# Gate and up weights of an expert stored side by side and loaded as one, and six expert buffers in place of five and a half, in a two-layer mixture-of-experts step

## The chip, the cores and the metric

One Trainium2 chip, one of its cores. The metric is the device time of one execution in microseconds (us); the kernel before was run three times, and the median of the three is its time.

## What is computed

Two groups of 128 tokens (a prompt and a sample, 256 tokens of width 1024) run through two layers. A layer modulates and normalises the tokens, mixes them with three kinds of attention, projects out, and then adds a mixture of experts. All data are 32-bit floats. Cut to what matters here, a layer's second half is

```
scores = sigmoid(x @ router_w)                    # 64 experts, 256 tokens
top 6 experts of each token, by groups            # gates = normalised scores * 2.5
routed = sum over a token's 6 experts of gate * ((silu(x @ w_gate[e]) * (x @ w_up[e])) @ w_down[e])
shared = (silu(x @ sh_w_gate) * (x @ sh_w_up)) @ sh_w_down
x = x + gate2 * (routed + shared)
```

`w_gate[e]` and `w_up[e]` are 1024 x 256, `w_down[e]` is 256 x 1024: 1 MB each, 3 MB for an expert, 64 experts in each of the two layers.

## The kernel before

TensorE holds tokens as weights of the array and streams the expert's matrices past them. Experts are sorted by how many tokens chose them, and worked off in rounds. Round 0 and round 1 take two fixed experts each (the fourth of them is loaded after the others). Then come ten turns (`TURNS`). A turn has a quad round (four experts with up to 32 tokens each, side by side in the array) and a pair round (two experts with up to 64 tokens each). That makes 22 rounds in a layer (`ROUNDS`). In the source, `m` is the turn and `r0` the number of rounds of the layers before.

`expert_round` is one round on TensorE: wait for the gate matrices and multiply (`gate_done`), wait for the up matrices and multiply (`up_done`), then gather tokens of the next round, scatter the results of the round before, wait for ScalarE and VectorE to form silu(gate) * up, turn it, wait for the down matrices, multiply (`down_done`). In the last pair round the scatter of the round before stands partly between gate and up. The shared expert's up part is worked in turn 1 (`UP_TURN`), its down part in turn 2 (`DOWN_TURN`).

All weights come over one queue, that of SyncE (SP), which runs its instructions in order: a wait for a buffer to come free holds every load behind it. Every matrix is loaded by itself, 128 rows (one for each partition) of 8 KB. There are these buffers in a turn:

- `gu[0..2]` for gate and up of the quad's first three experts, `dn[0..2]` for their downs. The layer's own order of the four places of `gu` stands in `expert_slot`.
- The fourth expert of the quad: gate in half of `gu[3]`, up in `fourth_up` (in the arena), because the other half of `gu[3]` holds the shared expert's up weights until turn 1; down in `fourth_dn`.
- The pair's first expert: gate in `fifth_gate` (half of `xh`, the tile of the normalised tokens, whose other half `hT` the shared expert reads until turn 1), up in `fifth_up`, down in `fifth_dn`.
- The pair's second expert has no buffer of its own. It uses `gu[0]` and `dn[0]` after the quad's first expert, and the next quad's first expert uses them after it.

`turn_loads` issues the loads of a turn: the pair's second expert as the quad is done with its gate, its up and its down; the next quad's experts 1 to 3; then, as the pair is done, the next quad's first expert, the downs, and the next pair's first expert. Which expert comes next is read from a table in memory (`expert_in`). After the last turn the pair's second expert is loaded as the last quad is done with `gu[0]`. In layer 1 the first three weights of the layer wait for `up_done` of the last quad of layer 0, the fourth for that of the last pair.

Of the kernel before, what the change touches and what calls it, by code (L numbers as in the profile page):

```python
# [29 lines left out]
P = 128  # L30
D = 1024
NC_ = D // P
# [176 lines left out]
def trunk(nc, t, out):  # L209
    ctx = ExitStack()  # L210
    with ctx:
# [150 lines left out]
        fifth_gate = xh[:, 0].rearrange("p c t -> p (c t)")  # L362
        fifth_up, fourth_up = carve(NC_ * FF), carve(NC_ * FF)
# [32 lines left out]
        def bc(ap, axis, n):  # L396
# [11 lines left out]
            quad_gate_in quad_up_in quad_dn_in pair_gate_in pair_up_in pair_dn_in  # L408
# [45 lines left out]
        for l in range(DEPTH):  # L454
            for n in range(starts[l], ends[l]):
                slot = item_slot[items[n]]
                cum[slot] += 32 if items[n][0] in ("shared", "mla") else 16
                loaded_at[items[n]] = cum[slot]
            for j in range(RING - 1):
                cum[expert_slot[l][j]] += 32  # L460
            fixed_at.append([cum[expert_slot[l][j]] for j in range(RING - 1)])
# [113 lines left out]
        def over_loads(sp, l):  # L575
            o = ov[l]
            with sp.If(over_flag(sp, l) > 0):
# [4 lines left out]
                with sp.Fori(0, E) as e:  # L582
# [3 lines left out]
                    for half, name in enumerate(("gate", "up")):  # L586
                        sp.dma_start(gu[:, expert_slot[l][1], half * NC_ * FF:(half + 1) * NC_ * FF],
                                     t[f"exp_w_{name}"][l, bass.ds(x, 1)].rearrange("e (p c) n -> (e p) (c n)", c=NC_)
                                     ).then_inc(o["w"], 16)
# [12 lines left out]
        def _(sp):  # L602
            def gate_or_up(l, x, half):
                return t[f"exp_w_{('gate', 'up')[half]}"][l, bass.ds(x, 1)].rearrange("e (p c) n -> (e p) (c n)", c=NC_)
# [4 lines left out]
            def gu_block(j, l, half):  # L609

                if j == RING:
                    return (fifth_gate, fifth_up)[half]
                if j == RING - 1 and half == 1:
                    return fourth_up
                return gu[:, expert_slot[l][j], half * NC_ * FF:(half + 1) * NC_ * FF]

            def dn_block(j):
                return (dn[:, j] if j < RING - 1 else (fourth_dn, fifth_dn)[j - RING + 1]).rearrange("p j n -> p (j n)")

            def load_fixed(j, l):  # L620
                slot = expert_slot[l][j]
                for half in range(2):
                    sp.dma_start(gu_block(j, l, half), gate_or_up(l, j, half)).then_inc(gu_loaded[slot], 16)

            def load_fixed_dn(j, l):
                sp.dma_start(dn_block(j if j < RING - 1 else RING), down(l, j)).then_inc(S["fixed_dn_in"], 16)

            def load_quad(j, l, x, part):
                if part == 2:
                    sp.dma_start(dn_block(j), down(l, x)).then_inc(S["quad_dn_in"], 16)  # L630
                else:
                    sp.dma_start(gu_block(j, l, part), gate_or_up(l, x, part)
                                 ).then_inc(S["quad_up_in" if part else "quad_gate_in"], 16)

            def load_pair(j, l, x, part):
                if part == 2:
                    sp.dma_start(dn_block(j), down(l, x)).then_inc(S["pair_dn_in"], 16)
                else:
                    sp.dma_start(gu_block(j, l, part), gate_or_up(l, x, part)
                                 ).then_inc(S["pair_up_in" if part else "pair_gate_in"], 16)  # L640
# [3 lines left out]
            for l in range(DEPTH):  # L644

                for n in range(starts[l], ends[l]):
# [7 lines left out]
                    elif l > 0:  # L654

                        sp.wait_ge(S["up_done"], ROUNDS * l - (1 if n - starts[l] < 3 else 0))
# [26 lines left out]
                    else:  # L683
# [4 lines left out]
                        if l > 0:  # L688
                            sp.wait_ge(S["sh_down"], l)
# [4 lines left out]
                for j in range(RING - 1):  # L694
                    sp.wait_ge(S["weights_used"], ends[l] - RING + j + 1)
                    load_fixed(j, l)
                    if j == 1:
                        load_fixed_dn(0, l)
                        load_fixed_dn(1, l)
                    if j == 2:  # L700
                        load_fixed_dn(2, l)
# [3 lines left out]
                for half in range(2):  # L705
                    sp.dma_start(gu_block(RING, l, half), gate_or_up(l, FIXED - 1, half)).then_inc(S["last_fixed_in"], 16)
                load_fixed_dn(FIXED - 1, l)
# [6 lines left out]
                load_quad(3, l, x3, 1)  # L714
                load_quad(3, l, x3, 2)
                sp.wait_ge(S["sh_gate"], l + 1)
                load_quad(3, l, x3, 0)
# [7 lines left out]
                sp.wait_ge(used[0], r0 + 2)  # L725
                load_quad(2, l, xs[2], 0)
                load_pair(RING, l, xf, 0)
                sp.wait_ge(used[1], r0 + 2)
                load_quad(2, l, xs[2], 1)
                load_pair(RING, l, xf, 1)  # L730
                sp.wait_ge(used[2], r0 + 2)
                load_quad(2, l, xs[2], 2)
                load_pair(RING, l, xf, 2)

                def turn_loads(m, at, last=False):


                    xl = expert_in(sp, l, at(pair_at(0) + 1))
                    xs = [expert_in(sp, l, at(quad_at(1) + j)) for j in range(4)]
                    xf = expert_in(sp, l, at(pair_at(1)))  # L740

                    for part in range(2):
# [1638 lines left out]
```

## Time and profile before

| | us |
|---|---|
| three runs | 1337.1, 1334.53, 1336.39 |
| median | 1336.39 |
| span of the profiled execution, first to last instruction | 1333.9 |
| TensorE busy in the span | 1227.3 (92%) |
| VectorE, ScalarE busy | 280.3, 239.2 |

The profiled execution has no time beside its span; the median of the three runs is 2.5 us above it. Read from HBM in the span: 493.60 MB, on average 372 GB/s with what was written. The page's slices are 33.3 us each; its chain of work that ended last lies to 67% on TensorE and to 25% on transfers. Core 0 is the only core, and its mean granted TensorE clock was 0.968 of full speed.

### The profile page before, as it was taken

The page shows a single profiled execution, that of the slowest core. Times are in us where ns is not written, and L with a number is a line of the kernel's source. Part 1 is how long each engine was busy: PE and PEld are TensorE (multiplying, and loading weights), DVE is VectorE, ACT ScalarE, POOL GpSimd, SP SyncE. Part 2 cuts the span into 40 slices and gives each one's busy share as a digit, 9 for nine tenths or more (in the row PEclk, how much of TensorE's full clock was granted, in tenths as well). Part 3 has the DMA queues.
Part 4 walks back from the last instruction along what each step waited for, and adds up shares of the span by engine and source line. Part 5 has one row for each costly group of instructions (what it writes and reads, how often), then busy time and mean ns, then how long its engine had stood idle before and what let it go on. Part 6 is the DMA issues. An engine that isn't in the chain of part 4 may idle for free.

```text
span 1333.9 us, 22736 instructions
## 1 busy us (share of the span) xinstructions
PE 1227.3 (92%) x9596; PEld 836.7 (63%) x9596; DVE 280.3 (21%) x720; ACT 239.2 (18%) x533; POOL 2.8 (0%) x13
## 2 busy tenths in 40 slices
PE   6999999999998889888999999999999889888986
PEld 4566687667765556556665668776767566556554
DVE  1352362111111010101034425411111010101012
ACT  2363131110011001000134431411010001010102
POOL 0000000000000000000000000000000000000000
PEclk9999999999999999889999999999999899889988
DMA  9878849999999999999956663999999999999992
GB/s 384 344 315 336 354 193 421 415 421 420 422 419 422 422 422 421 422 423 420 398 206 263 243 239 147 418 421 420 421 421 420 420 423 421 421 423 422 421 421 106
DMA packets 80657, 496.58 MB, mean 372 GB/s; under 512 B 10576, under 2 KB 12880, under 8 KB 24784
## 3 DMA queue, kind: packets, MB, share of 16 engines
q1 hardware_dynamic: 76528, 493.63, 90.2%
q10 hardware_dynamic: 4064, 2.00, 0.5%
q8 instruction: 51, 0.84, 0.2%
q14 instruction: 14, 0.11, 0.0%
HBM read 493.60 MB, written 2.00 MB: 372 GB/s over the span
## 4 chain that ended last, share of the span: by engine, by line
PE 67%; DMA 25%; DVE 3%; SPq 2%; issue 1%; ACT 1%; DVEq 0%; ACTq 0%
DMA dn<-in_exp_w_down 19%; PE PS L2206 15%; PE PS L2242 13%; PE PS L2133 8%; PE PS L2140 7%; PE PS L1710 7%; PE PS L2042 4%; DMA gu<-in_exp_w_gate 4%; PE PS L1652 2%; PE PS L1620 2%; PE PS L2091 1%; DMA gu<-in_w_ada_first 1%; PE PS L2182 1%; SPq L573 1%; PE PS L1941 1%
## 5 line engine op out<-in xcount | busy, mean ns | idle before, releaser
L2206 PE MATMUL PS<-gu,arena 128*32 128x256 f32 (+1 forms) x3072 | 316.8, 381 | 0.0
L2242 PE MATMUL PS<-arena 128*64 128x512 f32 (+1 forms) x336 | 180.5, 688 | 63.3 <-DMA dn<-in_exp_w_down 61.7
L2206 PEld LDWEIGHTS PS<-gu,arena 128*32 128x32 f32 (+1 forms) x3072 | 184.1, 118 | 79.2 <-issue 18.3
L2242 PE MATMUL PS<-dn,arena 128*32 128x512 f32 (+1 forms) x688 | 188.2, 641 | 0.0
L2133 PE MATMUL PS<-arena 128*128 128x128 f32 x1408 | 176.3, 278 | 0.5 <-ACT arena L1042 0.5
L2133 PEld LDWEIGHTS PS<-arena 128*128 128x128 f32 x1408 | 164.0, 192 | 17.8 <-issue 16.7
L2140 PE MATMUL PS<-arena 128*128 128x256 f32 x704 | 160.2, 380 | 1.4 <-ACT arena L1025 1.4
L2206 PE MATMUL PS<-arena 128*64 128x256 f32 (+1 forms) x672 | 152.0, 379 | 0.0
L2140 PEld LDWEIGHTS PS<-arena 128*128 128x128 f32 x704 | 130.2, 190 | 20.5 <-ACT arena L1025 3.2
L1531 DVE TENSOR_TENSOR arena<-arena,PS 128x256 f32<-128x256 f32 x44 | 18.5, 421 | 563.9 <-ACT arena L1038 563.9
L1025 ACT ACTIVATE arena<-PS 128x512 f32<-128x512 f32 x88 | 52.5, 597 | 462.9 <-PE PS L2242 462.9
L2242 PEld LDWEIGHTS PS<-arena 128*64 128x64 f32 (+1 forms) x336 | 44.8, 144 | 119.3 <-issue 116.6
L2206 PE MATMUL PS<-xh,arena 128*64 128x256 f32 x352 | 83.8, 393 | 14.8 <-DMA gu<-in_exp_w_gate 14.6
L2206 PEld LDWEIGHTS PS<-arena 128*64 128x64 f32 (+1 forms) x672 | 83.2, 124 | 21.6 <-issue 0.7
L2206 PEld LDWEIGHTS PS<-xh,arena 128*64 128x64 f32 x352 | 48.1, 141 | 52.2 <-DMA gu<-in_exp_w_gate 17.2
L2242 PEld LDWEIGHTS PS<-dn,arena 128*32 128x32 f32 (+1 forms) x688 | 48.7, 128 | 45.6 <-issue 42.8
L1525 DVE COPY arena<-PS 128x512 f32<-128x512 f32 x44 | 30.4, 691 | 210.2 <-PE PS L1620 210.2
L1038 ACT ACTIVATE arena<-PS 128x256 f32<-128x256 f32 x44 | 16.9, 383 | 308.0 <-PE PS L2206 308.0
L1710 PE MATMUL PS<-gu,xh 128*128 128x512 f32 (+1 forms) x160 | 51.7, 478 | 0.0
L1710 PE MATMUL PS<-xh,gu 128*128 128x256 f32 x192 | 43.7, 384 | 1.8 <-DVE xh L1136 1.8
L1710 PEld LDWEIGHTS PS<-xh,gu 128*128 128x128 f32 x192 | 35.6, 190 | 11.4 <-issue 6.7
L1710 PEld LDWEIGHTS PS<-gu,xh 128*128 128x128 f32 x160 | 26.7, 190 | 21.8 <-issue 21.3
(264 smaller groups left out, 1021.8 us busy)
## 6 DMA issues: line engine op xcount, KB each, us to landing
gu<-in_exp_w_gate SPq DMA_DIRECT2D x106, 1024.0 KB, 16.2
gu<-in_exp_w_up SPq DMA_DIRECT2D x86, 1024.0 KB, 17.6
dn<-in_exp_w_down SPq DMA_DIRECT2D x86, 1024.0 KB, 19.1
arena<-in_exp_w_up SPq DMA_DIRECT2D x42, 1024.0 KB, 15.0
arena<-in_exp_w_down SPq DMA_DIRECT2D x42, 1024.0 KB, 16.1
gu<-in_w_ada SPq DMA_DIRECT2D x20, 2048.0 KB, 8.9
xh<-in_exp_w_gate SPq DMA_DIRECT2D x22, 1024.0 KB, 11.2
gu<-in_w_in SPq DMA_DIRECT2D x8, 2048.0 KB, 13.3
```

What stands on the lines that cost most here:

```text
L1025: return A(yy[:, :, half], PS[:, 7 - n, :].rearrange("p (t c) -> p c t", c=NC_), ACT.Copy)
L1038: A(sact, PS[:, 5, 0:FF], ACT.Silu).then_inc(S["silu_ready"], 1)
L1525: return v.tensor_copy(turned_back, PS[:, 6, :])
L1531: tt(hh, sact, PS[:, 5, FF:2 * FF], ALU.mult).then_inc(S["hid_ready"], 1)
L1620: return pe.transpose(dst, src, ident[0:parts, 0:parts])
L1652: ins = mmul(PS[32 * j:32 * j + 32, 7, :], condw[:, 2 * quarter + c, :], wv[:, c, 512 * j:512 * j + 512], start=(quarter == 0 and c == 0), ...
L1710: ins = mmul(PS[0:lhs(k).shape[-1], bank, o:o + rhs(k).shape[-1]], lhs(k), rhs(k), start=(k == 0), stop=(k == NC_ - 1))
L2042: ins = mmul(PS[:, wo_bank(c), (c % 2) * T:(c % 2) * T + T], wo[k // 4][:, k % 4, c], mixT[:, k] if k < 4 else latent_T[:, k - 4], start=( ...
L2133: ins = mmul(PS[:, 4, (c % 4) * P:(c % 4) * P + P], h_tok[:, g, c], onehot[b][:, g], start=(g == 0), stop=(g == 1))
L2140: ins = mmul(PS[:, c // 2, (c % 2) * T:(c % 2) * T + T], yy[:, c], selT, start=(first and c % 2 == 0), stop=False, skip_group_check=True)
L2206: ins = mmul(PS[w * h:w * h + w, 5, FF * half:FF * half + FF], xg[:, k, w * h:w * h + w], weights[half][:, k], start=(k == 0), stop=(k == ...
L2242: ins = mmul(PS[w * h:w * h + w, 7 - n, :], hidT[:, j * P + w * h:j * P + w * h + w], weights[:, j, 512 * n:512 * n + 512], start=(j == 0) ...
```

## The change

1. On the host, gate and up of an expert are put side by side: row p of `exp_w_both` holds partition p's 8 KB of gate and then its 8 KB of up. One load of 2 MB, 128 rows of 16 KB, brings both. Where halves are still wanted (the first quad, the fourth expert of quads 1 and 2, and all of the last turn), a load takes 8 KB of each row.
2. `fifth` becomes one block of 16 KB a partition in the arena, where `fifth_up` and `fourth_up` were. `fourth_up` moves into the first half of `xh`, and `sixth` is the whole of `xh`. From the loads of turn 3 on (counted from 0), the shared expert is done with `hT` and with the half of `gu[3]`, so the quad's fourth expert has `gu[3]` and the pair's second has `sixth` and `dn[3]`: each of a turn's six experts has a buffer of its own.
3. `shared_turn_loads` issues the loads behind turns 0 to 2, still with the pair's second expert in `gu[0]`, but each whole and after `up_done`. `turn_loads` issues those behind turns 3 to 8: four gate-and-up loads as the quad's up is done, four downs as its down is done, two gate-and-up loads as the pair's up is done, two downs as its down is done. For the last turn (`last=True`) all gates come before all ups.
4. A quad or pair round waits for gate and up at once, but for the first and the last turn.
5. Layer 1's first four weights all wait for `up_done` of the last quad of layer 0.

```diff
-        fifth_gate = xh[:, 0].rearrange("p c t -> p (c t)")
-        fifth_up, fourth_up = carve(NC_ * FF), carve(NC_ * FF)
+        fifth = carve(2 * NC_ * FF)
+        sixth = xh.rearrange("p a c t -> p (a c t)")
+        fourth_up = sixth[:, 0:NC_ * FF]
...
+            def gate_and_up(l, x):
+                return t["exp_w_both"][l, bass.ds(x, 1)].rearrange("e p n -> (e p) n")
+
             def gate_or_up(l, x, half):
-                return t[f"exp_w_{('gate', 'up')[half]}"][l, bass.ds(x, 1)].rearrange("e (p c) n -> (e p) (c n)", c=NC_)
+                return t["exp_w_both"][l, bass.ds(x, 1), :, half * BLOCK:(half + 1) * BLOCK].rearrange("e p n -> (e p) n")
...
+            def place(j, l):
+
+                return (fifth, sixth)[j - RING] if j >= RING else gu[:, expert_slot[l][j], :]
+
+            def dn_place(j):
+
+                return (dn[:, j] if j < RING - 1 else (fourth_dn, fifth_dn, dn[:, RING - 1])[j - RING + 1]
+                        ).rearrange("p j n -> p (j n)")
+
+            def load_half(j, l, x, half, told):
+                at = half * BLOCK
+                sp.dma_start(place(j, l)[:, at:at + BLOCK], gate_or_up(l, x, half)).then_inc(S[told], 16)
+
+            def load(j, l, x, told):
+                sp.dma_start(place(j, l), gate_and_up(l, x)).then_inc(S[told], 16)
...
-                        sp.wait_ge(S["up_done"], ROUNDS * l - (1 if n - starts[l] < 3 else 0))
+                        sp.wait_ge(S["up_done"], ROUNDS * l - 1)
...
+                def shared_turn_loads(m):
+
+
+                    last = m == DOWN_TURN
+                    xl = expert_in(sp, l, slice(pair_at(m) + 1, pair_at(m) + 2))
+                    xs = [expert_in(sp, l, slice(quad_at(m + 1) + j, quad_at(m + 1) + j + 1)) for j in range(4)]
+                    xp = [expert_in(sp, l, slice(pair_at(m + 1) + j, pair_at(m + 1) + j + 1)) for j in range(1 + last)]
+
+                    sp.wait_ge(S["up_done"], m * 2 + (r0 + 3))
+                    load(0, l, xl, "pair_in")
+                    for j in (1, 2):
+                        load(j, l, xs[j], "quad_in")
...
+                    sp.wait_ge(S["down_done"], m * 2 + (r0 + 3))
+                    load_dn(0, l, xl, "pair_dn_in")
+
+                    sp.wait_ge(S["up_done"], m * 2 + (r0 + 4))
+                    load(0, l, xs[0], "quad_in")
+                    for j in range(1, 4):
+                        load_dn(j, l, xs[j], "quad_dn_in")
+                    sp.wait_ge(S["down_done"], m * 2 + (r0 + 4))
+                    load_dn(0, l, xs[0], "quad_dn_in")
+                    for j in range(1 + last):
+                        load(RING + j, l, xp[j], "pair_in")
...
                 def turn_loads(m, at, last=False):
...
-                    for part in range(2):
-                        sp.wait_ge(used[part], m * 2 + (r0 + 3))
-                        load_pair(0, l, xl, part)
-                    for part in range(2):
-                        for j in range(1, 4):
-                            load_quad(j, l, xs[j], part)
-                    sp.wait_ge(used[2], m * 2 + (r0 + 3))
-                    load_pair(0, l, xl, 2)
...
+                    def both(js, x, told, told_up):
+                        if last:
+                            for half in range(2):
+                                for j in js:
+                                    load_half(j, l, x[j - js[0]], half, (told, told_up)[half])
+                        else:
+                            for j in js:
+                                load(j, l, x[j - js[0]], told)
+
+                    sp.wait_ge(S["up_done"], m * 2 + (r0 + 3))
+                    both(range(RING), xs, "quad_in", "quad_up_in")
+                    sp.wait_ge(S["down_done"], m * 2 + (r0 + 3))
+                    for j in range(RING):
+                        load_dn(j, l, xs[j], "quad_dn_in")
+                    sp.wait_ge(S["up_done"], m * 2 + (r0 + 4))
+                    both(range(RING, RING + 2), xp, "pair_in", "pair_up_in")
+                    sp.wait_ge(S["down_done"], m * 2 + (r0 + 4))
+                    for j in range(2):
+                        load_dn(RING + j, l, xp[j], "pair_dn_in")
...
-                xf = turn_loads(m, lambda x: slice(m * PER_TURN + x, m * PER_TURN + x + 1), last=True)
-                xl = expert_in(sp, l, slice(pair_at(TURNS - 1) + 1, pair_at(TURNS - 1) + 2))
-
-                for part in range(3):
-                    sp.wait_ge(used[part], r0 + ROUNDS - 1)
-                    load_pair(0, l, xl, part)
-                    if part == 1:
-                        load_pair(RING, l, xf, 2)
+                turn_loads(m, lambda x: slice(m * PER_TURN + x, m * PER_TURN + x + 1), last=True)
```

## Rows read from the trace of the kernel before

**Rows 1.** The page's slices of 33.3 us: transfers' busy tenths, GB/s moved.

```profile
DMA  9878849999999999999956663999999999999992
GB/s 384 344 315 336 354 193 421 415 421 420 422 419 422 422 422 421 422 423 420 398 206 263 243 239 147 418 421 420 421 421 420 420 423 421 421 423 422 421 421 106
```

**Rows 2.** Windows, routed stages: engines' busy us, granted clock, DMA share, GB/s.

```profile
195.00:640.00 445.00, 405.68 (x3525) 276.83 (x3527) 58.14 (x144) 50.07 (x91) 0.00 (x0) 0.96 1.01 421
835.00:1290.00 455.00, 416.29 (x3629) 284.05 (x3632) 63.29 (x172) 54.29 (x102) 0.00 (x0) 0.95 1.01 421
```

**Rows 3.** Chain that ended last, layer 0's last turns: start us, us, what.

```profile
594.14 7.04 PE PS L2206 x128
...
608.85 3.62 PE PS L2242 x32
612.49 19.80 DMA dn<-in_exp_w_down
...
638.70 7.04 PE PS L2206 x128
...
656.98 3.60 PE PS L2206 x32
660.59 2.35 PE PS L2140 x10
662.94 3.60 PE PS L2206 x32
...
669.27 3.68 PE PS L2242 x16
...
684.96 21.88 PE PS L1710 x80
```

**Rows 4.** The same chain at layer 1's end.

```profile
1315.04 3.68 PE PS L2242 x16
```

**Rows 5.** SP's timeline, last expert load of layers 0 and 1, next load behind.

```profile
657.04 0.33 SPq L637 DMA_DIRECT2D dn<-in_exp_w_down  x1
658.19 0.39 SPq L664 DMA_DIRECT2D gu<-in_w_ada  x1
...
1302.81 0.33 SPq L637 DMA_DIRECT2D dn<-in_exp_w_down  x1
```

**Rows 6.** DMA issues in 656.9 to 657.5: KB each, us to landing.

```profile
dn<-in_exp_w_down SPq DMA_DIRECT2D x1, 1024.0 KB, 6.6
```

**Rows 7.** The same in 1302.5 to 1303.2.

```profile
dn<-in_exp_w_down SPq DMA_DIRECT2D x1, 1024.0 KB, 6.9
```

**Rows 8.** Windows around those two loads, columns as in rows 2.

```profile
655.00:660.00 5.00, 5.00 (x50) 2.47 (x44) 0.00 (x0) 1.19 (x2) 0.00 (x0) 1.00 0.81 308
1300.00:1305.00 5.00, 5.00 (x50) 2.24 (x44) 0.00 (x0) 1.19 (x2) 0.00 (x0) 1.00 0.83 331
```

**Rows 9.** DMA packets in 400 to 640, rows of 8 KB; share of 16 engines.

```profile
DMA packets 13903, 101.23 MB, mean 422 GB/s; under 512 B 1546, under 2 KB 1546, under 8 KB 1546
...
q1 hardware_dynamic: 13902, 101.23, 101.3%
```

**Rows 10.** The same in 188 to 200, rows of 8 KB.

```profile
DMA packets 707, 5.14 MB, mean 428 GB/s; under 512 B 80, under 2 KB 80, under 8 KB 80
...
q1 hardware_dynamic: 707, 5.14, 101.5%
```

**Rows 11.** The same in 6 to 10, rows of 16 KB alone.

```profile
q1 hardware_dynamic: 98, 1.61, 93.7%
```

**Rows 12.** SP's timeline, loads issued while and after turn 0's quad runs.

```profile
246.05 0.34 SPq L639 DMA_DIRECT2D gu<-in_exp_w_gate  x1
248.08 0.33 SPq L639 DMA_DIRECT2D gu<-in_exp_w_up  x1
```

**Rows 13.** DMA issues in 246 to 246.5 and, second, 184 to 184.4, queue empty.

```profile
gu<-in_exp_w_gate SPq DMA_DIRECT2D x1, 1024.0 KB, 6.8
...
gu<-in_exp_w_gate SPq DMA_DIRECT2D x1, 1024.0 KB, 5.0
```

**Rows 14.** DMA issues in 370.9 to 371.2, at turn 2's end.

```profile
dn<-in_exp_w_down SPq DMA_DIRECT2D x1, 1024.0 KB, 7.6
```

**Rows 15.** Window in which TensorE restarts after a wait; columns as in rows 2.

```profile
340.00:350.00 10.00, 7.33 (x56) 4.66 (x50) 0.00 (x0) 0.92 (x2) 0.00 (x0) 0.83 1.02 423
```

More of the change, by code:

```diff
@@ L585, in over_loads @@
                     x = expert_in(sp, l, bass.ds(e, 1))
[L586 to L589, printed above, removed]
+                    sp.dma_start(gu[:, expert_slot[l][1], :], t["exp_w_both"][l, bass.ds(x, 1)].rearrange("e p n -> (e p) n")
+                                 ).then_inc(o["w"], 16)
                     sp.dma_start(dn[:, 1].rearrange("p j n -> p (j n)"),
@@ L617, in dn_block @@
[L617 to L626, printed above, removed]
@@ new lines, in _ @@
+                load_dn(RING, l, xf, "pair_dn_in")
+                def shared_turn_loads(m):
[8 more added lines that the diff above has]
+                    if last:
+                        sp.wait_ge(S["weights_used"], number[("shared", l, 0)] + 1)
+                        load(3, l, xs[3], "quad_in")
+                    else:
+                        load_half(3, l, xs[3], 0, "quad_in")
+                        load_fourth_up(l, xs[3], "quad_in")
+                    sp.wait_ge(S["down_done"], m * 2 + (r0 + 3))
[8 more added lines that the diff above has]
+                        load(RING + j, l, xp[j], "pair_in")
+                    if last:
+                        sp.wait_ge(S["sh_down"], l + 1)
+                    for j in range(1 + last):
+                        load_dn(RING + j, l, xp[j], "pair_dn_in")
@@ L2251, in _ @@
                 t0 = TURNS * l + 1
[L2252 removed]
                 quad_dns = (dn[:, 0], dn[:, 1], dn[:, 2], fourth_dn)
[L2255 to L2263 removed]
+                FOURTHS = 16 * DOWN_TURN
@@ new lines, in _, with quad @@
+                quads_in, ups_in = l * (64 * TURNS + FOURTHS), l * 128
+                pairs_in, pair_ups_in = l * 32 * TURNS, l * 32
+                def quad(m, early=None, last=False):
+                    fourth = own[3] if early is None else (own[3][0], block_of(fourth_up))
+                    loaded = quads_in + (FOURTHS if early is None else 16 * early)
+                    ups = [(S["quad_up_in"], ups_in + (64 if early == 0 else 128))] if early == 0 or last else []
+                    expert_round(m, 2, own[0:3] + [fourth], quad_dns, [(S["quad_in"], m * 64 + (64 + loaded))], ups,
+                                 (S["quad_dn_in"], m * 64 + 64 * t0))
@@ new lines, in pair @@
+                def pair(m, early=None, last=False, between=None):
+                    second, second_dn = (halves(sixth), dn[:, RING - 1]) if early is None else (own[0], dn[:, 0])
+                    ups = [(S["pair_up_in"], pair_ups_in + 32)] if last else []
+                    expert_round(m, 3, (halves(fifth), second), (fifth_dn, second_dn), [(S["pair_in"], m * 32 + (32 + pairs_in))],
+                                 ups, (S["pair_dn_in"], m * 32 + 32 * t0), last=last, between=between)
@@ L2264, in _ @@
                 for m in range(DOWN_TURN + 1):
-                    quad(m)
-                    pair(m, between=shared_up if m == UP_TURN else shared_down if m == DOWN_TURN else None)
+                    quad(m, early=m)
+                    pair(m, early=m, between=shared_up if m == UP_TURN else shared_down if m == DOWN_TURN else None)
                 with pe.Fori(DOWN_TURN + 1, TURNS - 1) as m:
@@ L2269, in _ @@
                     pair(m)
-                quad(TURNS - 1)
+                quad(TURNS - 1, last=True)
                 o = ov[l]
```

109 lines of the change are left out of this document (43 added, 66 removed).

## The prediction

> **What bounds the kernel now.** I read the page's slices first. Transfers show 9 tenths or more and 415 to 423 GB/s without a gap in two long stretches, with a looser stretch at the start and one between the layers [rows 1]. The two long stretches are the routed experts of the two layers. Windows over them give a DMA share of 1.01 and 421 GB/s, in 195 to 640 and in 835 to 1290 [rows 2]; TensorE is busy for 406 of 445 us there, but is waiting for weights in the rest. The reader is to see that these stretches, 900 us of 1334, end when their bytes have come, whatever TensorE does, as long as SP has always issued the next load in time. Between the layers TensorE's own work sets the pace, and the change touches nothing there.
>
> The chain of waits then shows what a turn does [rows 3]: a quad starts (594.14), its down ends (608.85 + 3.62 = 612.47), and only then is the down of the pair's second expert issued, to land 19.8 us later; the pair's down and the next quad follow at once. A turn takes 638.70 - 594.14 = 44.56 us, and its 18 loads of 1 MB (1.0486 million bytes) at 422 GB/s [rows 9] take 18 x 2.485 = 44.7 us. TensorE's wait is the queue's wait. So there are three places where time can be won: what follows the last byte, holes in the queue, and the time per byte.
>
> I sum against the span of the profiled execution, 1333.9 us. The median 1336.4 is 2.5 us more; I take what lies around the span as unchanged and subtract from the median.
>
> **The end of a layer.** Before, the last load of layer 0 (the down of the last pair's second expert) is issued at 657.04 and lands 6.6 us later, 663.6 [rows 5, 6]. The pair's down ends at 669.27 + 3.68 = 672.95 [rows 3], 9.3 us behind that landing. In layer 1 it is 1302.81 + 6.9 = 1309.7 and 1315.04 + 3.68 = 1318.7, so 9.0 us [rows 4, 5, 7]. TensorE is last there, because the last quad began late.
>
> After, let E be the landing of a layer's last expert load. The last 18 loads come in the order 4 gates, 4 ups, 4 downs of the quad, 2 gates, 2 ups, 2 downs of the pair. Counted back at 2.485 us each, the quad's gates land at E - 34.8, its ups at E - 24.8, its downs at E - 14.9, the pair's gates at E - 9.9, its ups at E - 5.0. The pair of the turn before has its gates and ups at E - 49.7, and a round takes 18.3 us (594.14 to 612.47 [rows 3]), so it ends at E - 31.4. The last quad then: gates (half of 7.04) to E - 27.9; ups from E - 24.8 to E - 21.3; from the ups' end to the downs' start 608.85 - 601.18 = 7.67; downs 3.62, done at E - 10.0. The pair: gates 3.60 from E - 9.9, scatter 2.35, ups 3.60 to E - 0.4; 669.27 - 666.54 = 2.73 to the downs; 3.68; done at E + 6.1. That is 3.2 us less than 9.3, and 2.9 less than 9.0. **Gain 6.1 us in both layers**, if the clock holds: TensorE pauses about 3 us between the quad's gates and ups. In a stretch with a longer wait the granted clock was 0.83 of full speed over 10 us [rows 15]: 3.4 us of the ten at the lower level, 1.2 GHz, which does half the work and so loses 1.7 us. Bounds 0 and 1.7 us a layer; I take 0.5, since this pause is shorter: **loss 1.0**.
>
> Layer 0's gain must pass into layer 1. Its first weights land at 658.19 + 10.4 us before, and would now queue behind E: the first, 2 MB, at E + 5.0, the second, in shorter rows, at about E + 10.5. The first product with the second is at 684.96 [rows 3], 12.0 us after the pair's down, so at E + 18.1. Cover of 7.6 us; without it each us late would be a us lost. The fourth weight's wait for an earlier event costs nothing, as it stands behind E as well.
>
> **Holes in the queue.** The pair's second expert is loaded into a buffer that the last quad must leave, and there the queue runs dry: DMA share 0.81 in 655 to 660 and 0.83 in 1300 to 1305 [rows 8]. Against 1.0 that is 0.95 and 0.85 us. After, all loads of the last turn are issued long before they can start. Quad 8 has its gates and ups 28 loads before E, at E - 69.6, so its up is done at E - 62.5 and its down at E - 51.3, and there the last quad's loads go out; those of the last pair go out at up and down of pair 8, E - 42.7 and E - 31.4, with work queued up to E - 14.9. **Gain 1.8 us.**
>
> New holes could come in turns 0 to 2, where the pair's second expert still uses the first expert's buffer and is now issued at the quad's up, not at its gate. A load into an empty queue lands after 5.0 us, one issued at 246.05 after 6.8 [rows 13], so 1.8 us of work lay ahead of it. The whole load goes out at 248.08, where the up went before [rows 12]: 2.0 us later, a hole of 0.2 us. At turn 2's end the reserve is 7.6 - 5.0 = 2.6 us [rows 14]; the pair there starts with its whole load and not with its gate, at most one load or 2.5 us later. So 0.2 us of loss a layer as value, 0 and 2.7 as bounds: **loss 0.4**. From turn 3 on a quad's up is done 7 us after its gates and ups have landed, when 10 loads (24.8 us) still stand behind them: no hole. Fewer waits and fewer issues on SP cost nothing there; its table reads lie in the same reserve.
>
> **The time per byte.** The trace has rows of 16 KB only in the first 40 us. There 98 packets take 93.7% of 16 engines over 4 us: 612 ns each [rows 11]. Rows of 8 KB in 188 to 200: 101.5% of 16 x 12 us over 627 data packets (the 80 tiny ones charged to them), 311 ns each, 622 for two [rows 10]. In 400 to 640: 101.3% of 3840 us over 12356 data packets, 315 ns, 630 for two [rows 9]. An engine carries 8 rows of a load, so a whole load saves 8 x 9.7 = 77 ns by the quiet rows and 8 x 17.6 = 141 ns by the busy ones; nothing, if the rate is set elsewhere, since packet times add up to more than the engines' time. Ends 0 and 141 ns; I take 60, by the quiet rows, a little less for that overlap. Whole loads in a layer's dense stretch: 3 fixed experts, 2 in turn 0, 5 each in turns 1 and 2, 6 each in turns 3 to 8, none in turn 9: 51. **Gain 2 x 51 x 0.06 = 6.1 us** (0 to 14.4).
>
> The rows show the larger packet ahead by 1.5 to 3% [rows 9 to 11]. The Trainium skill, "DMA: Bandwidth & Descriptors", section "Why small descriptors are slow (HBM only)", has a fixed overhead of about 3 cycles for a packet of 32-byte beats and says that joining pays only up to 256 bytes. By it, as an estimate, two packets of 8 KB are 518 cycles and one of 16 KB 515, 0.6% or 29 ns a load: the sum would be 3.0 us in place of 6.1.
>
> **Sum:** 6.1 - 1.0 + 1.8 - 0.4 + 6.1 = 12.6 us; 1336.4 - 12.6 = **1323.8 us**. With all terms at their worse ends: 6.1 - 3.4 + 1.8 - 5.4 + 0 = -0.9, and no one cause makes them worse together; with the best, 6.1 + 1.8 + 14.4 = 22.3, 1314.1.
>
> **The rivals.**
> *The larger rows bring nothing.* Only order and buffers then count: 6.5 us, 1329.9. For it: the packet times of 16 engines add up to more than their time [rows 9, 10], so that something shared may set the rate. Against it: the packet times in [rows 10, 11], both of quiet stretches. 13 in 100. By the Trainium skill's 29 ns a load, as an estimate, it would be 1326.9, between this case and the forecast.
>
> *The end of a layer gives nothing.* The last round is a chain on TensorE; if its clock falls at both pauses, or layer 1's first weights come too late behind E, 5.1 us go: 1328.9. Against it: the 7.6 us of cover above, and a first pause that is shorter than the one in [rows 15]. 6 in 100.
>
> *The queue runs dry in the first turns.* Whole loads start the pairs of turns 1 and 2 later; if that reaches the loads behind them at full, 2.7 us a layer in place of 0.2: 1328.8. For it: the reserve of 1.8 us at 246 [rows 13]. Against it: the reserve of 2.6 us where the lateness has added up [rows 14]. 4 in 100. Two of these three together give 1334 to 1335, no change: 5 in 100.
>
> *Slower: the larger packets cost more.* In the dense stretch TensorE reads the same memory that the packets fill; two 8 KB packets are stretched there from 622 to 630 ns [rows 9, 10]. Each ns of a 16 KB packet over the 630 costs 2 x 51 x 8 = 0.82 us, from 1329.9 on. No change at 8 ns over, slower by 0.2% (2.7 us, about what a measurement of this kernel can tell from no change) from 11; at 645 ns 1342. Against it: 612 ns where they are seen, 3% under that bound. 6 in 100, of which 1 stays within 0.2%.
>
> The forecast as worked out, 1317 to 1328, has 62 in 100; a gain by the busy rows, 141 ns a load, 1315.5, has the last 4. Range for 8 in 10: 1315 to 1331, which holds the forecast, the cases of one rival alone and the gain by the busy rows (89 in 100, of which some run over at either side). Faster by over 0.2%: 62 + 13 + 6 + 4 + 4 = 0.89; within: 0.06; slower: 0.05.
>
> **What would show it.** Right: 422 GB/s rises to about 425 in the long stretches; 16 KB packets of 612 to 620 ns; a turn of 44.3 us; no wait of TensorE for the down of a pair; the layer's last down 6 us behind the last landing; no hole before it. Wrong: a DMA share under 1 in turns 0 to 2; packets over 630 ns; a wait at the first product of layer 1.

## The result: 8.3 us faster, where 12.6 were forecast

The changed kernel takes 1327.78 us (median of four, 1325.08 to 1329.84) beside 1336.1 for the kernel before in the same session: a ratio of 0.9936, 95% interval 0.9925 to 0.9948. The direction is as forecast and the time lies in the range, but the gain is two thirds of the forecast one. The span of the profiled execution fell by 8.5 us, from 1333.9 to 1325.4.

The slices and the queue's totals of the page after, in the columns of [rows 1]:

```profile
span 1325.4 us, 22620 instructions
...
DMA  9879849999999999999966663999999999999993
GB/s 386 335 316 350 340 184 420 404 423 413 428 424 426 424 428 427 426 424 424 419 229 257 246 235 144 422 415 424 427 408 423 423 430 424 427 424 429 423 420 135
...
q1 hardware_dynamic: 61552, 493.62, 90.0%
```

The two long stretches move 423 to 430 GB/s in most slices, where they moved 420 to 423. But each has slices that fell, in its first third: 404 and 413, and 415 and 408. The transfers in 400 to 640 of the changed kernel, beside [rows 9]:

```profile
DMA packets 9912, 102.05 MB, mean 425 GB/s; under 512 B 1100, under 2 KB 1100, under 8 KB 1100
...
q1 hardware_dynamic: 9910, 102.03, 100.8%
```

In the same 240 us 0.8% more bytes came, in fewer packets. The steady turn shows it too. SP's timeline, the loads of two turns' quads (start us, us, what):

```profile
512.06 1.88 SPq L627 DMA_DIRECT2D gu<-in_exp_w_both  x4
...
556.40 1.88 SPq L627 DMA_DIRECT2D gu<-in_exp_w_both  x4
```

A turn is 556.40 - 512.06 = 44.34 us; the one read in [rows 3] was 44.56, and the forecast was 44.3.

The end of layer 0 in the chain that ended last (start us, us, what), to be laid beside [rows 3]; lines of the source stand 25 lower than before, so L2231 is what L2206 was:

```profile
610.30 25.91 DMA gu<-in_exp_w_both
...
636.26 5.28 PE PS L2231 x64
641.54 1.98 PE PS L2158 x16
...
649.21 3.57 PE PS L2267 x32
652.78 3.60 PE PS L2231 x32
656.39 2.36 PE PS L2165 x10
658.74 3.60 PE PS L2231 x32
...
665.07 3.68 PE PS L2267 x16
```

No wait for a down is left in it. What TensorE waits for is the ups of the last quad (636.26), and these 64 products take 5.28 us. At full clock they take half of the 7.04 in [rows 3]. TensorE's timeline around them, with the wait in brackets, and then windows over them (us, PE busy with count, granted clock, DMA share, GB/s):

```profile
629.99 3.66 PE L2231 MATMUL PS<-gu,arena 128*32 128x256 f32 x64
636.26 5.28 PE L2231 MATMUL PS<-gu,arena 128*32 128x256 f32 x64 [2.60 <-DMA gu<-in_exp_w_both]
...
1271.53 3.66 PE L2231 MATMUL PS<-gu,arena 128*32 128x256 f32 x64
1277.61 5.35 PE L2231 MATMUL PS<-gu,arena 128*32 128x256 f32 x64 [2.43 <-DMA gu<-in_exp_w_both]
```

```profile
636.00:642.00 6.00, 5.74 (x68) 0.72 1.02 425
1277.00:1283.00 6.00, 5.39 (x65) 0.72 1.01 419
```

After pauses of 2.60 and 2.43 us the granted clock is 0.72 of full speed in the mean of six us, and the ups lose 5.28 - 3.66 = 1.62 and 5.35 - 3.66 = 1.69 us.

The last expert load of layer 0, on SP's timeline, and its landing:

```profile
634.54 1.98 SPq L630 DMA_DIRECT2D dn<-in_exp_w_down  x1
```

```profile
dn<-in_exp_w_down SPq DMA_DIRECT2D x1, 1024.0 KB, 26.5
```

It lands at 634.54 + 26.5 = 661.0, and the pair's down ends at 665.07 + 3.68 = 668.75, 7.7 us later. In layer 1 it is 7.8. Ahead of that landing the queue has no hole any more; the window in the columns of [rows 2], where [rows 8] has 0.81:

```profile
655.00:660.00 5.00, 5.00 (x36) 3.38 (x34) 0.00 (x0) 0.00 (x0) 0.00 (x0) 1.00 1.00 416
```

Last, the first turns, where new holes had been put at 0.2 us a layer. Windows, in the columns of [rows 2]; the first four are two stretches in each layer, the last two a close look:

```profile
245.00:255.00 10.00, 10.00 (x113) 7.89 (x106) 0.70 (x2) 0.98 (x2) 0.00 (x0) 1.00 0.91 351
327.00:333.00 6.00, 6.00 (x88) 2.94 (x88) 0.00 (x0) 1.20 (x2) 0.00 (x0) 1.00 0.92 360
...
887.00:893.00 6.00, 6.00 (x67) 4.73 (x59) 0.42 (x1) 0.98 (x2) 0.00 (x0) 1.00 1.01 385
967.00:974.00 7.00, 7.00 (x90) 3.21 (x90) 0.13 (x1) 1.20 (x2) 0.00 (x0) 1.00 0.89 336
```

```profile
248.00:249.00 1.00, 1.00 (x18) 0.50 (x11) 0.00 (x0) 0.13 (x1) 0.00 (x0) 1.00 0.81 328
249.00:250.00 1.00, 1.00 (x11) 1.00 (x11) 0.42 (x1) 0.25 (x1) 0.00 (x0) 1.00 0.25 90
```

Against 1.01 the first stretch lost 10 x 0.10 = 1.0 us and the second 6 x 0.09 = 0.5; in layer 1 it is 7 x 0.12 = 0.8. By the bytes it is more: in the same four windows the kernel before moved 402, 419, 422 and 417 GB/s, and what is missing against that comes to about 2 us in each layer. The queue was a quarter busy in 249 to 250, though the load in front landed only at 250.7 (issued at 242.45, 8.3 us): a landing is that of the last of 16 engines, and the others had run dry before.

The table splits each profiled execution at the issue of the first load of a layer's dense stream (the second fixed expert's, 184.21 before and 185.00 after in layer 0; the first fixed expert's goes out some 32 us ahead of it), the last expert load's landing, and the end of the last pair's down, each read as above. A sum of a row's four parts is not the span: what lies before the first load, between the layers and behind layer 1 is left out, and it hardly moves (156.5 us from the last down to the first load of layer 1's stream, before and after; 157.5 in "both of these" and in "gates twice"). A landing, as said, is that of the last engine. In the changed kernel the last load's came 2.5 and 2.6 us after the landing before it, in "first turns in halves" 3.9 and 4.0. So the two middle columns can shift against each other by over a us, and their sum is surer than either.

| kernel | time, ratio to before [95%] | first load to last landing, layers 0, 1 | last landing to last down, 0, 1 | span |
|---|---|---|---|---|
| before | 1336.1 | 479.4, 480.3 | 9.3, 9.0 | 1333.9 |
| changed | 1327.8, 0.9936 [0.9925, 0.9948] | 476.1, 477.2 | 7.7, 7.8 | 1325.4 |
| changed, again | 1328.3, 0.9943 [0.9929, 0.9956] | 477.7, 477.5 | 7.4, 7.6 | 1326.7 |
| halves | 1332.3, 0.9979 [0.9968, 0.9989] | 481.8, 480.9 | 4.9, 5.1 | 1329.4 |
| rows alone | 1332.0, 0.9974 [0.9964, 0.9984] | 476.3, 476.8 | 9.6, 9.5 | 1328.5 |
| first turns in halves | 1323.9, 0.9915 [0.9901, 0.9930] | 475.8, 476.7 | 6.2, 5.1 | 1320.6 |
| scatter between | 1326.7, 0.9926 [0.9912, 0.9939] | 477.1, 478.4 | 5.6, 5.7 | 1323.5 |
| both of these | 1323.5, 0.9900 [0.9885, 0.9915] | 475.5, 476.6 | 6.0, 5.2 | 1321.4 |
| last turn whole | 1335.6, 0.9998 [0.9989, 1.0007] | 476.8, 476.2 | 10.8, 12.0 | 1332.4 |
| gates twice | 1334.4, 0.9986 [0.9977, 0.9995] | 477.5, 477.4 | 12.5, 6.5 | 1331.5 |
| gates twice, layer 1 | 1333.0, 0.9979 [0.9968, 0.9989] | 476.4, 478.0 | 7.7, 12.9 | 1331.5 |

### The profile page after: what moved, and what is told of

It is laid out like the page before. It is cut to its first block, busy times and chain, and to the rows that moved or that the text cites. A ratio compares the mean times of both kernels' runs of the same rounds, so it can differ in the third digit from the quotient of the medians.

```text
span 1325.4 us, 22620 instructions
## 1 busy us (share of the span) xinstructions
PE 1220.9 (92%) x9596; PEld 834.4 (63%) x9596; DVE 280.4 (21%) x720; ACT 239.4 (18%) x533; POOL 2.8 (0%) x13
## 4 chain that ended last, share of the span: by engine, by line
PE 54%; DMA 36%; SPq 3%; DVE 3%; issue 2%; ACT 1%; DVEq 0%; ACTq 0%
DMA gu<-in_exp_w_both 35%; PE PS L2231 17%; PE PS L1735 7%; PE PS L2067 4%; PE PS L2158 4%; PE PS L2267 4%; PE PS L2165 3%; PE PS L1677 2%; PE PS L1645 1%; DMA gu<-in_w_in 1%; PE PS L2116 1%; SPq L624 1%; SPq L627 1%; PE PS L1858 1%; PE PS L1869 1%
## 5 line engine op out<-in xcount | busy, mean ns | idle before, releaser
L2231 PE MATMUL PS<-gu,arena 128*32 128x256 f32 (+1 forms) x2848 | 237.5, 416 | 65.0 <-DMA gu<-in_exp_w_both 65.0
L2231 PEld LDWEIGHTS PS<-gu,arena 128*32 128x32 f32 (+1 forms) x2848 | 131.7, 124 | 158.8 <-DMA gu<-in_exp_w_both 72.3
L2231 PE MATMUL PS<-arena 128*64 128x256 f32 x704 | 159.9, 386 | 8.9 <-DMA gu<-in_exp_w_both 8.9
L2267 PE MATMUL PS<-dn,arena 128*32 128x512 f32 (+1 forms) x688 | 160.2, 596 | 0.0
L2267 PE MATMUL PS<-arena 128*64 128x512 f32 (+1 forms) x336 | 152.6, 597 | 2.3 <-DVE arena L1550 1.6
L2231 PEld LDWEIGHTS PS<-arena 128*64 128x64 f32 x704 | 96.0, 139 | 67.8 <-issue 19.0
L2231 PE MATMUL PS<-xh,arena 128*64 128x256 f32 (+1 forms) x544 | 122.0, 380 | 0.0
L2267 PEld LDWEIGHTS PS<-dn,arena 128*32 128x32 f32 (+1 forms) x688 | 42.2, 118 | 45.7 <-issue 42.8
L2231 PEld LDWEIGHTS PS<-xh,arena 128*64 128x64 f32 (+1 forms) x544 | 70.6, 132 | 0.3 <-issue 0.2
L2267 PEld LDWEIGHTS PS<-arena 128*64 128x64 f32 (+1 forms) x336 | 38.2, 124 | 38.9 <-issue 35.0
```

What stands on the lines that cost most here:

```text
L2231: ins = mmul(PS[w * h:w * h + w, 5, FF * half:FF * half + FF], xg[:, k, w * h:w * h + w], weights[half][:, k], start=(k == 0), stop=(k == ...
L2267: ins = mmul(PS[w * h:w * h + w, 7 - n, :], hidT[:, j * P + w * h:j * P + w * h + w], weights[:, j, 512 * n:512 * n + 512], start=(j == 0) ...
```

## The experiments

All are edits of the changed kernel, except the second of the first group.

**The rows, and the order with the buffers.** The changed kernel is run once more as a measure of what two executions differ by. "Halves" splits each whole load of it in two loads with 8 KB rows and keeps order and buffers; "rows alone" takes the kernel before, with its buffers and order, and loads gate and up whole wherever that order allows.

```diff
             def load(j, l, x, told):
-                sp.dma_start(place(j, l), gate_and_up(l, x)).then_inc(S[told], 16)
+                for half in range(2):
+                    load_half(j, l, x, half, told)
...
```

> The changed kernel once more, beside the others of this group. Both theories: 0.994 of the kernel before, some 8 us less, as when it was first timed.

> The changed kernel, with every whole load of gate and up issued as two loads of 8 KB rows, gate first; buffers, order and waits stay. Theory (the long stretches end with their bytes): in the changed kernel whole loads land 4.90 us apart, where two loads of 8 KB rows took 4.97, so 51 of them in a layer are worth 3.6 us; this kernel is 7 us slower than the changed one, 1335, its turn back at 44.7 us. Rival (larger rows bring nothing; the six buffers and the order of need give the gain, since no pair waits for its down any more): the time stays at 1328, the turn at 44.3.

```diff
-                    for part in range(2):
-                        sp.wait_ge(used[part], m * 2 + (r0 + 3))
-                        load_pair(0, l, xl, part)
...
+                    sp.wait_ge(S["up_done"], m * 2 + (r0 + 3))
+                    load(0, l, xl, "pair_in")
+                    for j in (1, 2):
+                        load(j, l, xs[j], "quad_in")
+                    load_half(3, l, xs[3], 0, "quad_in")
+                    load_fourth_up(l, xs[3], "quad_in")
...
```

> Whole loads alone: the buffers, the order and the last turn of the kernel before (the pair's second expert goes through the first expert's buffer in every turn, and is loaded last), with gate and up in one load wherever they lie side by side, that is for all but the quad's fourth expert. Theory: 49 whole loads in a layer at 0.07 us, less a hole of about 1.3 us in the first turns, so 2.1 us a layer: 4 us under the kernel before, 1332, with the hole before the last load and the 9 us behind it still there; pairs wait for their downs as before. Rival (the gain is that of the six buffers): no faster than the kernel before, 1336.

The repeat gave 1328.26. Its layer 0 took 1.6 us longer from first load to last landing than in the first execution, so one profiled execution sizes such a stretch no better than that. Rows alone gave 1331.99, 3.6 us under its group's 1335.62 of the kernel before, and moved 425 GB/s in 400 to 640. The transfers of "halves" there:

```profile
DMA packets 13897, 101.23 MB, mean 422 GB/s; under 512 B 1541, under 2 KB 1541, under 8 KB 1541
...
q1 hardware_dynamic: 13895, 101.21, 101.3%
```

That is [rows 9] again, to the second digit. So the rate goes with the rows, and "halves" is 4.0 us over the repeat of the changed kernel, though its ends of a layer are 2.5 us shorter. Its time was 1332.27 where 1335 or 1328 had been expected: nearer to the first, and below it, because its ups ran at full clock. TensorE's timeline there:

```profile
640.67 3.66 PE L2235 MATMUL PS<-gu,arena 128*32 128x256 f32 x64 [2.77 <-DMA gu<-in_exp_w_both]
```

The pause of 2.77 us is longer than the changed kernel's 2.60, and the clock did not fall. In the repeat it was 2.88 us in layer 0 and 2.72 in layer 1, and it fell in both: 5.03 and 5.15 us for the ups. The length of the pause alone doesn't decide.

What the larger rows are worth is read best from the steady turns. TensorE's timeline, the starts of two quads in the changed kernel and then in "halves":

```profile
503.07 8.77 PE L2231 MATMUL PS<-gu,arena 128*32 128x256 f32 x128 [6.02 <-DMA gu<-in_exp_w_both]
547.38 8.80 PE L2231 MATMUL PS<-gu,arena 128*32 128x256 f32 x128 [5.99 <-DMA gu<-in_exp_w_both]
...
506.51 8.78 PE L2235 MATMUL PS<-gu,arena 128*32 128x256 f32 x128 [6.23 <-DMA gu<-in_exp_w_both]
551.24 8.60 PE L2235 MATMUL PS<-gu,arena 128*32 128x256 f32 x128 [6.38 <-DMA gu<-in_exp_w_both]
```

A turn is 547.38 - 503.07 = 44.31 us with whole loads and 551.24 - 506.51 = 44.73 with halves, from the same order and buffers: 0.42 us for six whole loads, 70 ns each. In both kernels TensorE waits 6 us for a quad's loads and then takes 8.6 to 8.8 us for products that take 7.04 in [rows 3]. That costs nothing here, because the bytes set the turn.

**The holes and the clock.** "First turns in halves" loads the pair's second expert of turns 0 to 2 gate first, as the quad is done with its gate, and the pair starts with the gate. "Scatter between" fills the pause in the last quad with work that stood behind the ups. "Both of these" has both.

```diff
                     sp.wait_ge(S["up_done"], m * 2 + (r0 + 3))
-                    load(0, l, xl, "pair_in")
...
+                    sp.wait_ge(S["gate_done"], m * 2 + (r0 + 3))
+                    load_half(0, l, xl, 0, "pair_in")
+                    sp.wait_ge(S["up_done"], m * 2 + (r0 + 3))
+                    load_half(0, l, xl, 1, "pair_up_in")
...
```

> The changed kernel, where in turns 0 to 2 the pair's second expert is loaded in halves again, its gate as the quad's gate is done, and the pair starts with the gate. Theory: the holes in the queue after turn 0's quad and turn 1's pair (1.5 us in layer 0, 1.2 in layer 1) close, three whole loads a layer are given up at 0.07 us: 2.3 us less than the changed kernel, 1325.5. Rival (work per byte and the end of a layer are all that counts; short holes in the first turns are made good later): no change against the changed kernel within 0.5 us.

```diff
                         ins.then_inc(S["up_done" if half else "gate_done"], 1)
+                        if fill and half == 0:
+                            pe.wait_ge(S["y_out"], m * 4 + 2 * (r0 + u))
+                            scatter()
...
-                    elif u > 0:
+                    elif u > 0 and not fill:
...
```

> In the last quad of each layer the scatter products of the round before (32 products, 3.57 us) stand between the gate and the up products, where the changed kernel's TensorE waits 2.60 and 2.43 us for the loads of the ups and then runs the ups at the lower clock, 5.28 and 5.35 us in place of 3.66. Theory (the clock falls because TensorE stands still in this pause, and that is what is missing from the forecast at the end of a layer): with no pause the ups take 3.66 us, they start about 1 us later, the scatter no longer stands behind the downs, and the end of a layer after its last load falls from 7.7 to about 6 us: 1.6 us a layer, 3 us in all, 1324.5 us. Rival (the ups are slow for another reason than the pause, or the last loads set the end anyway): no change, 1327.8 us.

> The change with halves in the first three turns' pairs (1323.9 us by itself) and with the scatter between the last quad's gate and up products. Theory: the stream has no holes and the ups run at full clock in every execution: at most what the second edit gives alone, less what the first already gave at the end of a layer (6.2 and 5.1 us after the last load there, with 3.66 us ups): 1322 to 1324 us. Rival (the two gains add in full): 1320.6 us.

The first turns in halves took 1323.93. Windows of it, where the changed kernel has 0.91 and 0.92:

```profile
245.00:255.00 10.00, 10.00 (x112) 7.89 (x105) 0.66 (x2) 0.98 (x2) 0.00 (x0) 1.00 1.01 395
327.00:333.00 6.00, 6.00 (x116) 3.64 (x112) 0.00 (x0) 0.28 (x1) 0.00 (x0) 1.00 1.02 421
```

The holes are gone. But this run doesn't size them: its ups also took 3.66 us in both layers, after pauses of 1.84 and 1.71 us, and by the table most of its gain stands behind the last landing, which was late there. The clean comparison is between the two kernels with the scatter in the pause, whose ups all run at full clock: 1326.67 with the holes, 1323.46 without, 3.2 us for the two layers. From first load to last landing it is 1.6 and 1.8 us. So the holes cost about 1.6 us a layer, less the little that three whole loads a layer give, which the edit splits.

The scatter in the pause brought 1.1 us by the medians, with intervals that overlap, and 1.9 by the spans, where 3 had been expected. The chain of waits in its layer 0 says why:

```profile
623.40 28.16 DMA xh<-in_exp_w_both
651.56 0.14 issue
651.70 3.67 PE PS L2231 x32
655.37 2.35 PE PS L2165 x10
657.73 3.60 PE PS L2231 x32
...
664.05 3.68 PE PS L2270 x16
```

The 1.62 us that the ups no longer lose are there, but the last pair now waits for its own gates, which land at 651.56, and all that follows hangs on that landing: 16.2 us to the end of the down. TensorE had begun this pair at 652.78 in the changed kernel; more than that difference, 1.1 us, was not to be had in this layer. With both edits the time was 0.5 us lower than with the first alone, within what executions differ by.

**The halves in the last turn.** Loaded whole like the others:

```diff
-                turn_loads(m, lambda x: slice(m * PER_TURN + x, m * PER_TURN + x + 1), last=True)
+                turn_loads(m, lambda x: slice(m * PER_TURN + x, m * PER_TURN + x + 1))
...
```

> The changed kernel with whole 2 MB loads in the last turn of a layer too, in place of gate and up halves. Theory (the halves are there so that the gates' products run while the ups land, and the end of a layer counts in full): each end of a layer grows by about one round of 64 gate products (3.66 us) and the larger rows give back about 0.4 us: +3.3 us a layer, +6.5 us, 1334 us. Rival (the end of a layer is set by the last loads alone, whatever their order): no change or -0.8 us for the larger rows, 1327 us.

1335.64 us: the whole gain is gone. The end behind the last landing grows by 3.1 and 4.2 us. TensorE's timeline, all 128 products of the last quad in one piece after a wait:

```profile
636.25 9.04 PE L2231 MATMUL PS<-gu,arena 128*32 128x256 f32 x128 [5.79 <-DMA gu<-in_exp_w_both]
```

**More work in the pause.** The last quad's gate products twice, first in both layers, then in layer 1 alone.

```diff
-                        for k in range(NC_):
-                            for h, weights in enumerate(gus):
-                                ins = mmul(...)
+                        for again in range(2 if fill and half == 0 else 1):
+                            for k in range(NC_):
+                                for h, weights in enumerate(gus):
+                                    ins = mmul(...)
...
-                                 (S["quad_dn_in"], m * 64 + 64 * t0))
+                                 (S["quad_dn_in"], m * 64 + 64 * t0), fill=last)
```

> The last quad's 64 gate products are computed twice, with the same result, which adds 3.66 us of TensorE work into the pause of 2.60 and 2.43 us before the ups and leaves the order of everything else. Theory (the clock falls in the pause): the ups start 1.05 us later but take 3.66 in place of 5.28 us and end 0.6 us earlier; two layers, about -1.2 us, 1326.6 us: more work, and not slower. Rival (the ups are slow for another reason): they stay at 5.3 us and start 1.05 us later, +2.1 us, 1329.9 us.

```diff
-                                 (S["quad_dn_in"], m * 64 + 64 * t0), fill=last)
+                                 (S["quad_dn_in"], m * 64 + 64 * t0), fill=last and l == 1)
```

> The last quad's gate products computed twice in layer 1 alone. When both layers did so, the ups ran at full clock in both, layer 1's end fell from 7.8 to 6.5 us after the last load, but in layer 0 TensorE stood still for 4.45 us ahead of the pair's gates, though their load had landed 0.6 us before, and the kernel took 6.6 us more. Theory (that stall comes with the 64 added products of layer 0): layer 0 is as in the changed kernel (7.7 us after its last load, ups at about 5.3 us, no stall), layer 1 keeps its 1.3 us, and the time is about 1326.5 us. Rival (the stall has nothing to do with layer 0's added products): it is still there, or another of 4 us or more in layer 1, and the time is 1331 us or more.

The theories of both missed: 1334.38 and 1333.02 us. In the second the rival's outcome came, another stall of over 4 us, in layer 1, and a time above 1331. The chain of the first in layer 0, and then that of the second in layer 1:

```profile
631.00 10.50 PE PS L2232 x192
...
652.74 4.45 issue
657.19 5.36 PE PS L2232 x32
```

```profile
1271.87 10.50 PE PS L2232 x192
...
1293.61 4.28 issue
1297.89 6.04 PE PS L2232 x32
```

The 192 products run at full clock, 10.50 us for three times 3.5, so without the pause there was no fall, as the theory had it; in layer 1 of the first kernel the end fell to 6.5 us, 1.3 less. But ahead of the last pair TensorE stands still for 4.3 to 4.5 us, and then the pair's gates run at the lower clock (5.36 and 6.04 in place of 3.60). Run in layer 1 alone, the edit leaves layer 0 as it was and puts the stall in layer 1. So the stall goes with the added products, but not everywhere: layer 1 of the first kernel has them too, and no stall. The pair's gates had landed (652.2 in the first). The profile names no releaser. In both stretches one packet of the instruction queue comes by (654.39 to 655.41 and 1295.08 to 1296.10), and TensorE goes on 1.8 us after its end; on the changed kernel's page 51 of them carry 0.84 MB, 16.5 KB each; that TensorE waited there for its own instructions is a reading that fits and isn't shown. The Trainium skill, "Advanced Engine Details and Errata", section "ISA Cache", gives lines of 16 KB, 256 instructions, and a cache of 128 KB on TensorE; the packets' size agrees, and no run here shows which instruction waited.

**The bytes.** Half of each down in turns 4 to 8 is loaded; the products still run, so this kernel leaves out data and its results are wrong.

```diff
-            def load_dn(j, l, x, told):
-                sp.dma_start(dn_place(j), down(l, x)).then_inc(S[told], 16)
+            def load_dn(j, l, x, told, part=1):
+                n = 2 * D // part
+                sp.dma_start(dn_place(j)[:, 0:n], down(l, x)[:, 0:n]).then_inc(S[told], 16)
...
-                        load_dn(j, l, xs[j], "quad_dn_in")
+                        load_dn(j, l, xs[j], "quad_dn_in", 1 if last else 2)
```

> In turns 4 to 8 of each layer only the first 1024 of a row's 2048 floats of each down matrix are loaded; the products still run, on what lies there, so this leaves out half of those downs' data. A turn loads 15 MB in place of 18. Theory (the bytes set the turn from the fourth on): a turn falls from 44.3 us to 44.3 x 15 / 18 = 36.9 us, which is also about what TensorE's two rounds take (18.3 and 18.0 us): 10 turns by 7.4 us = -74 us, 1254 us. Rival (the turn is set by waits between rounds and buffers, not by bytes): less than half of it, over 1290 us.

1258.75 us (0.9417 [0.9403, 0.9431]), 69 us less than the changed kernel, where 74 or less than half of it was expected. SP's timeline of two turns:

```profile
462.11 1.88 SPq L627 DMA_DIRECT2D gu<-in_exp_w_both  x4
...
498.70 1.88 SPq L627 DMA_DIRECT2D gu<-in_exp_w_both  x4
```

A turn is 36.6 us. With 18 MB the bytes set it; with 15 they and TensorE come out even (in 1040 to 1220 TensorE is busy for 179.99 of 180 us, at a DMA share of 1.01).

## Why the forecast came out as it did

By its own terms, in us of the span, both layers together:

| term | forecast | measured |
|---|---|---|
| end of a layer, by order and buffers | -6.1 | -6.1 |
| clock in the last quad's pause | +1.0 | +3.3 |
| old holes closed | -1.8 | -1.8 |
| new holes in the first turns | +0.4 | about +3 |
| time per byte | -6.1 | -7.7, what is left |
| ahead of the dense stream | 0 | +0.8 |
| sum | -12.6 | -8.5 |

From the first load to the last landing the two layers gained 3.3 and 3.2 us; holes and bytes share these 6.5, and the bytes' row is what the holes leave. The old holes are sized by the busy share. By the bytes moved they were 2.4 us and the new ones 3.9, and the bytes' row would be 8.0.

**What bounds the kernel** was right: the bytes (the run with half downs), and at a layer's end the chain on TensorE behind them.

**The end of a layer** was right step by step. The ups were to start at E - 24.8 and started at 661.06 - 636.26 = 24.8 before E; from their end to the downs it was to be 7.67 us and was 649.21 - 641.54 = 7.67. Take the clock's 1.62 and 1.69 away and the ends are 6.0 and 6.1, where 6.1 stood. The run with the last turn whole shows that it is the halves there that make this term. In kernels whose ups ran at full clock the ends lie between 4.9 and 6.2, and there the last load landed 3.2 to 4.0 us after the one before it and not 2.5, so that the agreement to 0.1 us is in part luck. The rival that the end gives nothing falls, though of its 6.1 us only 2.8 came. That layer 0's gain passes whole into layer 1 held: 156.5 us from one layer's last down to the first load of the next one's stream.

**The clock** is the first step that failed, in size. The fall in the pause was seen, with 1.7 us a layer as its upper bound from [rows 15], but 0.5 was taken "since this pause is shorter". It was the bound, 1.62 and 1.69. A shorter pause was no reason for a smaller loss: in nine pauses of 1.7 to 2.9 us (two executions of the changed kernel, the halves, the first turns in halves, and layer 0 of "gates twice, layer 1") the ups lost 1.4 to 1.7 us five times and nothing four times. What decides which is open.

**The new holes** are the second, and the larger. The reserve at 246 was read from landings, and the landing hides that most engines are done earlier: the empty time was 1.0 us by the busy share, 1.2 by the bytes, and not 0.2. The load went out 0.9 us later than its forerunner (249.01 in place of 248.08), but 0.8 of that is the later start of the whole stream, which moves the reserve along. At the end of turn 1 no reserve was read at all; "where the lateness has added up" was looked for at turn 2's end [rows 14], and the second hole lies at 329.5. The rival of the dry queue, which had 4 in 100 and 2.7 us a layer, was more than half true.

**The time per byte** was right. What the holes leave is 7.7 / 102 = 75 ns for each whole load, and the steady turns give 70. The 16 KB packets took 615 ns on average in 400 to 640, within the 612 to 620 that were to show it. Rows alone gained 3.6 us (interval 2.1 to 4.8), and their two stretches to the last landing are 3.1 and 3.5 us shorter, 60 to 70 ns a load, with holes of their own in the first turns still in them (that execution was 1.5 us below its kernel's median). 60 had been forecast, from quiet rows. The rival that the larger rows bring nothing falls, and so does that of larger packets being slower. The forecast had set beside its own sum an estimate from the Trainium skill, "DMA: Bandwidth & Descriptors", section "Why small descriptors are slow (HBM only)", of 29 ns a load. The measured 60 to 75 are over twice that, so here the measurement decides.

**Ahead of the dense stream** the changed kernel was 0.8 us later, and every other kernel with the new layout 0.5 to 1.9 later. Most of it is there before any expert's weights are loaded: SP's first issue of `w_ada` stands at 35.33 before and at 35.94 after. With one profile of the kernel before, the cause stays open.

## What to carry to other kernels

Where a stream of loads sets the time, look at a reserve in the queue by the engines' busy share in windows of a us, not by landings, and at each place where a load has been moved behind a later event. Small last loads are worth keeping even where large ones move bytes faster: here the halves in the last turn carry about as much as the whole change. Where TensorE pauses just ahead of the chain that ends a stage, count the loss of a clock fall in full, move waiting work into the pause, and then look which landing is the next floor.

## What the runs showed of the hardware

Ahead of the same 64 products, with TensorE busy before, the clock fell after pauses of 2.43, 2.45, 2.60, 2.72 and 2.88 us and not after 1.71, 1.84, 1.99 and 2.77; with work in place of the pause it fell in none of seven layers. The 2.77, in the kernel with halves, breaks what would else be an order by length.

SP itself can stand at an issue. In the last turn the loads have nothing to wait for, and yet, with ten loads on the way, the next issue takes 6.30 us and most later ones 2 us each, where the ones before take 0.33. The chain of the changed kernel shows it:

```profile
603.30 0.33 SPq L624
...
603.82 6.30 SPq L624
```

Loads still landed 2.5 us apart, so it cost nothing here; but what stands behind such an issue on SP is late by as much.

64 more products in straight-line code on TensorE took 3.5 us, and in two of the three layers that had them a stall of 4.3 to 4.5 us came some 11 us after the products behind them.
